# A fifth page buffer, keys and values re-placed, softmax by heads, and the convolution's root taken earlier in the second mixer of a decoder step

## The chip, the cores and the metric

The kernel runs on one core of one Trainium2 chip. The metric is the device time of one execution in microseconds (us). A measurement of this kernel tells about 0.2% from no change.

## What is computed

A two-layer decoder trunk handles 512 prompt tokens and 8 sample tokens in one pass (520 columns, model width 1024). Layer 0 is a gated convolution beside gated linear attention; layer 1, where the change lies, is forgetting attention beside a 31-tap causal convolution. Both layers end in a SwiGLU product. Cut to what matters, layer 1 is:

```python
q, k, v, f, a, gate = split(x @ w_in)            # 20 tiles of 128 columns, and f
# forgetting attention, 8 heads of 64
o_prompt = softmax(causal(q @ k.T / 8 + decay)) @ v          # 512 x 512, by blocks of 128 queries
o_sample = softmax([q @ k_past.T / 8 + decay, own]) @ [v_past, v]   # 8 tokens, 2048 past rows each, paged
# convolution module
u = a * sigmoid(gate)
y = silu(layernorm(causal_conv31(u) + bias))
out = concat(o, y) @ w_out
```

The past keys and values lie in pages of 128 rows by 8 heads by 64 (256 KB in fp32), 16 pages for each of 8 samples: 128 pages of keys and 128 of values, 67.1 MB in all, found through a page table.

## The kernel before

Each projection is a sequence of tiles: 128 output columns by 520 tokens, 48 fp32 matmul pairs over 8 blocks of the contraction and 3 terms (high by high, low by high, high by low parts of an fp32 split; `three`, line 1114). Weights come in four raw slots; ScalarE makes the rounded part (line 446), GpSimd or, from the sixth tile of this projection on, VectorE the rest (`weight_rest`, line 2434). Accumulators alternate between two pairs of PSUM banks, so tile m+2 waits until VectorE has taken tile m (`taken`, line 2266).

The second mixer's projection "cd_in" has tiles 0 to 19, written (i, j) in the code with m = 4i + j: queries (0 to 3), gate and input of the convolution in pairs (4 to 11), keys (12 to 15), values (16 to 19). Between its tiles TensorE does the sample tokens' past keys (`key_slots`, line 1521): a page slot holds 4 pages (1 MB), one batch of 16 pages is 4 slots, and 32 slots hold all keys, 32 all values. Key slots come two behind each tile from tile 6 on, the first four behind tile 5. TensorE counts every slot it has read in `pages_free`, and SyncE's queue (`page_slot`, line 379) waits for that count before it issues the slot's four transfers. There are four page buffers. SyncE is one queue in order: page slots and weight slots stand in it alternately, a weight slot waiting for an earlier one to be split (line 329).

After the last tile comes the attention over the prompt, 16 steps (line 1677), one per pair of heads and block of queries, in the order of widths 512, 128, 384, 256. In step n TensorE issues `scores(n+1)`, `turned(n)` (transposes the probabilities), two value slots (line 1628) and `outputs(n)`. Beside it VectorE takes the negative maxima of both heads in one instruction (`unit_max`, line 2443), ScalarE the exponentials, head by head, with one signal for both (`exps`, line 806), VectorE both reciprocals in one (`inverse_sum`, line 2447), ScalarE scales the probabilities (`probabilities`, line 816) and copies what was transposed (`turned_copy`, line 863). The convolution's 124 taps are VectorE instructions on 128 x 512 (`taps`, line 2386), 64 of them beside the tiles (`TAPS_BESIDE`) and 60 in the steps (`STEP_TAPS`), up to three between a maximum and its reciprocal (line 2559).

The sample tokens' softmax runs in two parts of four batches: scores copied (`score_rows_of`), transposed (`turn_scores`), decay added (`add_decay`), maximum over pages and rows (`maxima`, `maxima_turned`, `maxima_diagonal`, `maxima_cast`), shifted, exponentiated (`cached_exps`), and spread out for the value slots (`stage_p`). The forget gates' rows (`forget_gates`, line 2328, three parts) must be there before `scores(0)`.

Then "cd_out" multiplies in two halves of the contraction: attention rows first, convolution rows second (line 1698). The convolution's layer norm lies beside the first half: `conv_variance`, the root on ScalarE (`conv_deviation`, line 877, issued inside `halves_before_ln`), one reciprocal of 520 columns (line 2592), and four scalings.

```python
for n in range(STEPS):                       # TensorE, line 1677
    if n < STEPS - 1: scores(n + 1)
    turned(n)
    if 2 * n + 4 < 4 * NB: value_slot(2 * n + 4); value_slot(2 * n + 5)
    outputs(n)
```

Of the kernel before, what the change touches and what calls it, by code (L numbers as in the profile page):

```python
# [14 lines left out]
P = 128  # L15
# [33 lines left out]
CD_GROUPS = (CD_Q, CD_GATE, CD_A, CD_K, CD_V)  # L49
STEPS = 16  # L50
TAPS_BESIDE = {(1, 2): 5, (1, 3): 3, (2, 0): 7, (2, 1): 5, (2, 2): 7, (2, 3): 5, (3, 0): 2, (3, 1): 4, (3, 2): 1, (3, 3): 6, (4, 0): 6, (4, 1): 7, (4, 2): 3, (4, 3): 3}
STEP_TAPS = (5, 5, 5, 4, 5, 5, 4, 5, 4, 5, 4, 5, 4, 0, 0, 0)
CONV_AT = 13
UNIT_TILES = (3, 0, 2, 1)

# [16 lines left out]
def bass_hybrid_step(nc, A, O):  # L72
    with ExitStack() as ctx:
# [118 lines left out]
        pages = at("pages", [P, 4, 4, 512], o_k)  # L192
# [7 lines left out]
        w_f = at("w_f", [P, 32 * KD + P], o_z + CD_K * TB)  # L200
# [92 lines left out]
        page_in = [sem(f"page_in{i}") for i in range(4)]  # L293
# [27 lines left out]
        def _(sp):  # L321
# [57 lines left out]
            def page_slot(cache, ids, count):  # L379

                sp.wait_ge(pages_free, count + 1)
                s = used_slot[0] % 4
                used_slot[0] += 1
                for g in range(4):
                    sp.dma_start(pages[:, s, g, :], cache[bass.ds(ids[4 * s + g], 1)].rearrange("o p n -> p (o n)"))\  # L385
                      .then_inc(page_in[s], 16)

            used_slot = [0]

            def weights_and_keys(i, name, k):  # L390

                for j in range(4):
                    if j % 2 == 0:
                        ids = page_ids((i - 1) * 32 + 16 * (j // 2))
                    for h in range(2):
                        page_slot(A["cache_kt"], ids, (i - 1) * 8 + (2 * j + h))
                    if name == "cd_in" or j < SPLIT:
                        weight_slot(name, k, j)

            with sp.Fori(1, 4) as i:  # L400
                weights_and_keys(i, "cd_in", i + 1)
            weights_and_keys(4, "cd_out", 0)

            def values(b):
                ids = page_ids(b * PAGES)
                for s in range(4):
                    page_slot(A["cache_v"], ids, b * 4 + (32 + s))

            values(0)
            sp.wait_ge(slot_used, SPLIT + PH["cd_in"][0] + TILES_CD)  # L410
            sp.dma_start(conv_state[:], A["conv_d_state"]).then_inc(state_in, 16)
            with sp.Fori(1, NB) as b:
                values(b)
# [20 lines left out]
        def _(act):  # L434
# [354 lines left out]
            def gate_shifted(t):  # L789

                act.wait_ge(cd_scaled, 4 + t + 1)
                dst = pj2[:, CD_GATE + t, :]
                nc.scalar.activation(dst, dst, ACT.Sigmoid, bias=wgb[:, 4 + 2 * t, 1:2]).then_inc(cd_done, 1)

            def score_rows_of(part):

                act.wait_ge(pages_free, 16 * part + 20)
                act.wait_ge(kt_done, part)
                nc.scalar.activation(score_rows[:], ps[:, 5 + 2 * part, :], ACT.Copy).then_inc(ks_copied, 1)
# [6 lines left out]
            def exps(n):  # L806
                w, b = P * (UNIT_TILES[n % 4] + 1), n % 2
                act.wait_ge(neg_max, n + 1)
                if n >= 2:
                    act.wait_ge(p_turned, n - 1)  # L810
                for h2 in range(2):
                    last = nc.scalar.activation(prob[:, b, h2, 0:w], ps[:, h2, 0:w], ACT.Exp, bias=tiny[:, 2 * b + h2:2 * b + h2 + 1],
                                                accum_out=tiny[:, 4 + 2 * b + h2:5 + 2 * b + h2])
                last.then_inc(exp_done, 1)

            def probabilities(n):
                w, b = P * (UNIT_TILES[n % 4] + 1), n % 2
                act.wait_ge(r_ready, n + 1)
                for h2 in range(2):
                    last = nc.scalar.activation(prob[:, b, h2, 0:w], prob[:, b, h2, 0:w], ACT.Copy,  # L820
                                                scale=tiny[:, 8 + 2 * b + h2:9 + 2 * b + h2])
                last.then_inc(p_ready, 1)

            def at_slot(i, j):
# [12 lines left out]
                if i in (1, 2) and j % 2 == 0:  # L837
                    gate_shifted(2 * i - 2 + j // 2)
                elif i == 3:
                    shifted(3, j, 8 + j)  # L840
                elif i == 4:
                    shifted(4, j, 12 + j)
                if j == 3 and i in (2, 4):
                    score_rows_of(i // 2 - 1)
                if (i, j) == (4, 2):
                    cached_exps(0)
# [48 lines left out]
            for n in range(STEPS):  # L895
# [6 lines left out]
                if n == 3:  # L902
                    cached_exps(1)
                if n in (CONV_AT + 1, CONV_AT + 2):
                    conv_squares(n - CONV_AT - 1)
# [6 lines left out]
            def conv_norm(j):  # L912

                if j == 0:
                    conv_deviation()
                elif j == 1:
# [5 lines left out]

            halves_before_ln("cd_out", 3, conv_norm)
# [7 lines left out]
        def _(pool):  # L931
# [141 lines left out]
            pool.wait_ge(pages_free, 4 + 64)  # L1073
# [20 lines left out]
        def _(pe):  # L1094
            pe.sem_inc(slot_used, SPLIT)
            pe.sem_inc(pages_free, 4)
# [26 lines left out]
            def product(name, split=None, idx=None, ln=None, rows=x_rows, order=range(KD), behind_tile=None, behind_body=None,  # L1123
                        behind_slot=None, inside=None):
# [6 lines left out]
                def body(i, first_slots=False, behind=None):  # L1131
                    for j in range(4):
# [20 lines left out]
                        else:  # L1153
                            pe.wait_ge(acc_free[j % 2], t // 2 + i * 2 + j // 2 + 1)
                            out = [ps[:, 2 * (j % 2) + h, 0:end - HT if h else HT] for h in range(2)]
                            for nth, k in enumerate(order):
# [13 lines left out]
                                if nth == KD - 1:  # L1170
                                    mm.then_inc(slot_used, 1)
                                if first_slots and j == 3 and k == 3 and ln is not None:
# [18 lines left out]
                if behind_tile:  # L1191
                    for i in range(1, slots // 4):
                        body(i, behind=lambda j, i=i: behind_tile(i, j))
# [306 lines left out]
            def scores(n):  # L1500
# [6 lines left out]
                else:  # L1507
                    pe.wait_ge(exp_done, n)
# [8 lines left out]
                for h2 in range(2):  # L1517
                    mm = nc.tensor.matmul(ps[:, h2, P * tt:w], ident_b[:], causal_b[:], start=False, stop=True)
                mm.then_inc(s_ready, 1)

            def key_slots(i, j):

                two, b = j // 2, 2 * i + j // 2 - 2
                if (i, j) == (1, 0):
                    return
                if j % 2 == 0 or b == 0:
                    if b == 0:
                        pe.wait_ge(ln_std, 2)
                    else:
                        if b == 1:  # L1530
                            pe.wait_ge(decay_ready, 1)
                        if b == 5:
                            turn_scores(0)
                    pe.wait_ge(q_staged, b + 1)
                first, last = b % 4 == 0, b % 4 == 3
                for s in range(4) if b == 0 else (2 * (j % 2), 2 * (j % 2) + 1):
                    pe.wait_ge(page_in[s], 64 * b + 64)
                    for pair in range(4):
                        for g in range(4):
                            mm = nc.tensor.matmul(ps[32 * g:32 * g + 32, 5 + 2 * (b // 4), P * s:P * s + P],  # L1540
                                                  q_wide[:, two, 32 * pair:32 * pair + 32], pages[:, s, g, P * pair:P * pair + P],
                                                  start=first and s == 0 and pair == 0, stop=last and s == 3 and pair == 3)
                    mm.then_inc(pages_free, 1)
# [11 lines left out]
                if i == 2 and j % 2 == 0:  # L1555
                    forget_logits(two)
                elif i == 2:
                    forget_parts_added(two)
                if (i, j) == (4, 0):
                    self_scores()  # L1560
                elif (i, j) == (4, 1):
                    maxima_turned(0, 4)
                elif (i, j) == (4, 2):
                    maxima_cast(0, 4)
                    scores(0)
# [24 lines left out]
            product("cd_in", split=3 * KD, ln=1, behind_tile=key_slots)  # L1590

# [13 lines left out]
            def turned(n):  # L1605
                pe.wait_ge(p_ready, n + 1)
# [4 lines left out]
                for h2 in range(2):  # L1611
                    for c in range(UNIT_TILES[n % 4] + 1):
# [15 lines left out]
            def value_slot(u):  # L1628
# [6 lines left out]
                pe.wait_ge(page_in[s], 64 * (NB + b + 1))  # L1635
                for g in range(4):
                    mm = nc.tensor.matmul(ps[32 * g:32 * g + 32, 5 + 2 * (b // 4), :], p_blocks[:, b % 2, 4 * s + g, :],  # L1637
                                          pages[:, s, g, :], start=s == 0 and b % 4 == 0, stop=s == 3 and b % 4 == 3)
# [30 lines left out]
            value_slot(0)  # L1669
            value_slot(1)  # L1670
            turn_scores(1)
            for c in range(3):
                values_turned(c)
            value_slot(2)
            value_slot(3)
            values_turned(3)
            for n in range(STEPS):
                if n < STEPS - 1:
                    scores(n + 1)
                if n == 0:  # L1680
                    maxima_turned(1, 6)
                elif n == 1:
                    maxima_cast(1, 6)
                elif n == 5:
                    cached_sums()
                turned(n)
                if 2 * n + 4 < 4 * NB:
                    value_slot(2 * n + 4)
                    value_slot(2 * n + 5)
# [3 lines left out]
                if n in (CONV_AT, CONV_AT + 1):  # L1693
                    conv_mean(n - CONV_AT)
            value_sums(1)
# [36 lines left out]
        def _(dve):  # L1732
# [524 lines left out]
            def tile_of(m):  # L2257

                if m // 4 in (1, 2):
                    t = (m - 4) // 2  # L2260
# [15 lines left out]
            def of_rows(m):  # L2276
# [5 lines left out]
                if m // 4 in (1, 2) and m % 2:  # L2282
# [30 lines left out]
            def stage_query(b):  # L2313

                dve.wait_ge(pages_free, b * 4)
# [449 lines left out]
```

## Time and profile before

| what | value |
|---|---|
| median of 3 runs | 1339.43 us (1338.85 to 1341.08) |
| the profiled execution's own time | 1338.81 us |
| its span, first to last instruction | 1337.0 us |
| TensorE busy | 1309.9 us, 98% |
| VectorE / ScalarE / GpSimd busy | 784.6 / 452.2 / 545.0 us |
| mean granted clock of TensorE | 0.995 |

The profile shows one execution. A window's busy time says how much of a stretch an engine worked; a wait names the instruction that ended it; a chain follows the work that ended last backwards. In this profile "cd_in" ends near 783 us, the 16 steps run to about 884 us, and "cd_out" follows.

### The profile page before, as it was taken

How to read it: one execution, taken by the hardware profiler on the slowest of the kernel's cores; microseconds unless marked ns; L12 is line 12 of the kernel's file. 1: busy time of each engine (PE TensorE's matmuls, PEld its weight loads, DVE VectorE, ACT ScalarE, POOL GpSimd, SP SyncE). 2: the span in 40 equal slices, each digit the busy share in tenths (PEclk: the TensorE clock that was granted, in tenths of full speed). 3: DMA queues.
4: the chain of work that ended last, by engine and by line, in shares of the span. 5: the costliest groups of instructions: out<-in, count | busy, mean ns of one | idle time of the engine just before them, and what ended most of it. 6: DMA issues, size and time to landing. Idle time of an engine off the chain costs nothing.

```text
span 1337.0 us, 28496 instructions
## 1 busy us (share of the span) xinstructions
PE 1309.9 (98%) x11612; PEld 1242.0 (93%) x11612; DVE 784.6 (59%) x1011; ACT 452.2 (34%) x600; POOL 545.0 (41%) x245
## 2 busy tenths in 40 slices
PE   9999999999999999999999988899999999999997
PEld 8999999999999999999999963489999999999996
DVE  2465768787655553223888968757787554440045
ACT  3521243443332232222424235554443323321123
POOL 3434333466655564334200020013465565564353
PEclk9999999999999999999999989999999999999998
DMA  7222232233333232222699989942233222332211
GB/s 261 92 70 74 79 93 72 69 111 82 97 97 94 83 122 87 96 86 64 231 357 317 310 292 404 396 157 82 79 95 94 82 91 94 94 114 87 87 44 64
DMA packets 84572, 180.53 MB, mean 135 GB/s; under 512 B 25993, under 2 KB 26122, under 8 KB 83986
## 3 DMA queue, kind: packets, MB, share of 16 engines
q1 hardware_dynamic: 83810, 175.57, 40.1%
q0 software_dynamic: 688, 3.92, 0.9%
q8 instruction: 54, 0.88, 0.3%
q14 instruction: 20, 0.16, 0.0%
HBM read 173.40 MB, written 6.05 MB: 134 GB/s over the span
## 4 chain that ended last, share of the span: by engine, by line
PE 92%; SPq 3%; DMA 2%; DVE 2%; issue 1%; ACT 0%; ACTq 0%; DVEq 0%
PE ps L1119 83%; SPq L385 2%; PE ps L1540 2%; DMA pages<-in_cache_v 1%; PE ps L1275 1%; PE ps L1637 1%; DMA x<-in_xt 0%; PE ps L1241 0%; PE ps L1511 0%; PE ps L1418 0%; DVE pj L2595 0%; PE ps L1658 0%; SPq L375 0%; PE ps L1624 0%; PE ps L1331 0%
## 5 line engine op out<-in xcount | busy, mean ns | idle before, releaser
L934 POOL TENSOR_TENSOR wl<-raw,wh 128x1024 fp32r<-128x1024 f32 (+1 forms) x163 | 451.6, 2771 | 499.9 <-ACT wh L446 494.3
L1119 PE MATMUL ps<-xh,wh 128*128 128x260 f32 x2112 | 433.5, 286 | 1.8 <-DVE xl L1927 1.4
L1119 PE MATMUL ps<-xl,wh 128*128 128x260 f32 x2112 | 428.0, 284 | 0.0
L1119 PE MATMUL ps<-xh,wl 128*128 128x260 f32 x2112 | 426.6, 284 | 0.0
L446 ACT ACTIVATE wh<-raw 128x1024 fp32r<-128x1024 f32 (+1 forms) x178 | 198.9, 1117 | 526.1 <-PE ps L1119 526.0
L1119 PEld LDWEIGHTS ps<-xh,wh 128*128 128x128 f32 x2112 | 329.4, 189 | 8.5 <-issue 5.0
L1119 PEld LDWEIGHTS ps<-xl,wh 128*128 128x128 f32 x2112 | 328.8, 189 | 0.0
L1119 PEld LDWEIGHTS ps<-xh,wl 128*128 128x128 f32 x2112 | 327.5, 189 | 0.0
L1119 PE MATMUL ps<-hh,wh 128*128 128x260 f32 x704 | 142.1, 283 | 0.0
L1119 PE MATMUL ps<-hh,wl 128*128 128x260 f32 x704 | 141.5, 282 | 0.0
L1119 PE MATMUL ps<-hl,wh 128*128 128x260 f32 x704 | 141.3, 282 | 0.0
L1955 DVE SCALAR_TENSOR_TENSOR hid_t<-hid_t,wgb,gate_t 128x520 f32<-128x520 f32 x42 | 113.4, 2701 | 2.3 <-ACT gate_t L601 0.9
L1885 DVE COPY wgb<-ps 128x2 f32<-128x2 f32 x88 | 13.9, 158 | 169.5 <-PE ps L1119 169.4
L1119 PEld LDWEIGHTS ps<-hl,wh 128*128 128x128 f32 x704 | 108.6, 188 | 0.0
L1119 PEld LDWEIGHTS ps<-hh,wh 128*128 128x128 f32 x704 | 108.4, 188 | 0.1
L1119 PEld LDWEIGHTS ps<-hh,wl 128*128 128x128 f32 x704 | 108.3, 188 | 0.0
L2398 DVE SCALAR_TENSOR_TENSOR pj<-upad_flat,par,pj 128x512 f32<-128x512 f32 x120 | 83.9, 743 | 0.6
L989 POOL TENSOR_TENSOR hl<-hid_t,hh 128x520 f32 (+1 forms) x42 | 56.4, 1343 | 59.5 <-ACT hh L605 59.5
L605 ACT ACTIVATE hh<-hid_t 128x520 fp32r<-128x520 f32 (+1 forms) x42 | 26.8, 639 | 146.6 <-DVE hid_t L1955 146.6
L1769 DVE SCALAR_TENSOR_TENSOR x<-x,ps 128x520 f32<-128x520 f32 x8 | 5.6, 696 | 97.1 <-PE ps L1119 97.1
L1807 DVE SCALAR_TENSOR_TENSOR x<-x,ps 128x520 f32<-128x520 f32 x8 | 5.6, 696 | 84.1 <-PE ps L1119 84.1
L1751 DVE COPY pj<-ps 128x520 f32<-128x520 f32 x24 | 16.7, 698 | 63.7 <-PE ps L1119 63.6
(364 smaller groups left out, 1449.5 us busy)
## 6 DMA issues: line engine op xcount, KB each, us to landing
raw<-in_w_f_in SPq DMA_DIRECT2D x88, 512.0 KB, 3.6
pages<-in_cache_kt SPq DMA_DIRECT2D x128, 256.0 KB, 4.3
pages<-in_cache_v SPq DMA_DIRECT2D x128, 256.0 KB, 4.7
raw<-in_w_f_out SPq DMA_DIRECT2D x32, 704.0 KB, 4.1
raw<-in_w_ab_in SPq DMA_DIRECT2D x23, 512.0 KB, 3.6
raw<-in_w_cd_in SPq DMA_DIRECT2D x20, 512.0 KB, 5.2
raw<-in_w_ab_out SPq DMA_DIRECT2D x8, 512.0 KB, 3.5
raw<-in_w_cd_out SPq DMA_DIRECT2D x8, 512.0 KB, 6.4
```

Source lines behind the costliest of these rows:

```text
L385: sp.dma_start(pages[:, s, g, :], cache[bass.ds(ids[4 * s + g], 1)].rearrange("o p n -> p (o n)"))\
L446: nc.scalar.activation(wh[:, j % SPLIT, 0:b * P], raw[:, j, 0:b * P], ACT.Copy).then_inc(w_rounded, 1)
L605: nc.scalar.activation(hh[:, bass.ds(m, 1), :].rearrange("p o n -> p (o n)"), (up_0 if first else hid_t)[:], ACT.Copy)\
L934: nc.gpsimd.tensor_tensor(wl[:, j % SPLIT, 0:b * P], raw[:, j, 0:b * P], wh[:, j % SPLIT, 0:b * P].bitcast(F32), ALU.subtract).then_inc(w_ ...
L989: nc.gpsimd.tensor_tensor(hl[:, bass.ds(m, 1), :].rearrange("p o n -> p (o n)"), src[:], hh[:, bass.ds(m, 1), :].rearrange("p o n -> p (o ...
L1119: mm = nc.tensor.matmul(out[h], w[:, slot, block_at * P:block_at * P + P], rows[k][:, HT * h:end if h else HT], start=start and a, stop=st ...
L1275: mm = nc.tensor.matmul(out, rows, rows.rearrange("p (n b) -> p n b", b=2 * half)[:, :, half:], start=True, stop=True)
L1540: mm = nc.tensor.matmul(ps[32 * g:32 * g + 32, 5 + 2 * (b // 4), P * s:P * s + P], q_wide[:, two, 32 * pair:32 * pair + 32], pages[:, s, g ...
L1751: V.tensor_copy(dst[:, bass.ds(m, 1), :].rearrange("p o (h n) -> p (o h) n", h=2), acc(j))\
L1885: V.tensor_copy(wgb[:, at, :], ps[:, 2 * j + 1, HT:HT + 2]).then_inc(wgb_ready, 1)
L1955: V.scalar_tensor_tensor(out=up[:], in0=up[:], scalar=wgb[:, at, 1:2], in1=gate[:], op0=ALU.add, op1=ALU.mult)\
L2398: ins = V.scalar_tensor_tensor(out=out, in0=upad[:, t, j:j + TP], scalar=wd[:, t, j:j + 1], in1=out, op0=ALU.mult, op1=ALU.add)
```

## The change

- A fifth page buffer: it lies in the rows of the values' projection until that is needed (up to slot 33, counted over all 64), and from the next use on in raw weight slots 2 and 3, for which SyncE waits until all tiles of cd_in are split. The forget gates' weights move to the unused end of a slot of `wl`. SyncE's loops over pages become straight code, with a list of how many page slots stand ahead of each weight slot.
- The order of tiles becomes queries, two gate/input pairs, keys, two pairs, values. Gates are shifted and multiplied accordingly (sigmoid at i = 1 and i = 3).
- Four key slots lie inside tile 5 (after 6 of its 8 blocks), the others two or three behind each of tiles 6 to 15; two value slots lie behind each of tiles 16 to 19, and 24 are left for the steps.
- The first half of the sample softmax comes some four tiles earlier, the second part's `turn_scores`, `add_decay`, `maxima` and `maxima_turned` move from the steps to tiles 17 to 19; `forget_gates(2)` moves to tile 16.
- Maxima, their signals, reciprocals and probabilities go head by head.
- 73 taps beside the tiles, 3 ahead of the steps, 48 in the first 12 steps, one or two between a maximum and a reciprocal.
- The end: `conv_mean` ahead of `outputs`, `value_sums(1)` and the sample outputs inside step 15, ScalarE's root right behind the split of the attention rows, the reciprocal by halves.

```diff
+CD_GROUPS = (CD_Q, CD_GATE, CD_K, CD_GATE, CD_V)
+TAPS_BESIDE = {(1, 2): 6, (1, 3): 5, (2, 0): 7, (2, 1): 7, (2, 2): 7, (2, 3): 7, (3, 0): 4, (3, 1): 3, (3, 2): 5, (3, 3): 4, (4, 0): 2, (4, 1): 8, (4, 2): 4, (4, 3): 4}
+TAPS_AHEAD = 3
+STEP_TAPS = (4, 4, 4, 4, 4, 4, 4, 4, 4, 4, 4, 4, 0, 0, 0, 0)
+KEYS_WITHIN = 4
+KEYS_BEHIND = {6: 2, 7: 3, 8: 3, 9: 2, 10: 3, 11: 3, 12: 3, 13: 3, 14: 3, 15: 3}
+VALUES_BEHIND = {16: 2, 17: 2, 18: 2, 19: 2}
+STEP_VALUES = (2, 2, 1, 2, 1, 1, 1, 2, 2, 2, 1, 2, 2, 2, 0, 0)
+PAGE_SLOT = [(u + (u > LAST_IN_ROWS)) % 5 for u in range(64)]
+PAGES_ASKED = (2, 2, 1, 4, 2, 3, 3, 2, 3, 3, 3, 3, 3, 2)
...
+            def page_slots(first, behind):
+                for u in range(first, behind):
+                    if u % 4 == 0:
+                        of_batch[0] = page_ids(u // 4 % NB * PAGES)
...
+                    if page_of(u) is pages[5]:
+                        sp.wait_ge(w_rest, PH["cd_in"][0] + TILES_CD)
+                    sp.wait_ge(pages_free, used_when_free(u))
...
+            for m in range(TILES_CD - 8 + SPLIT):
+                page_slots(issued, issued + PAGES_ASKED[m])
+                issued += PAGES_ASKED[m]
+                weight_slot("cd_in" if m < TILES_CD - 8 else "cd_out", 2 + m // 4 if m < TILES_CD - 8 else 0, m % 4)
...
             def exps(n):
-                act.wait_ge(neg_max, n + 1)
                 for h2 in range(2):
+                    act.wait_ge(neg_max, 2 * n + h2 + 1)
...
+            def unit_max(n):
+                for h2 in range(2):
+                    at_ = 2 * (n % 2) + h2
+                    dve.wait_ge(s_ready, 2 * n + h2 + 1)
+                    V.tensor_reduce(tiny[:, at_:at_ + 1], ps[:, h2, 0:P * (UNIT_TILES[n % 4] + 1)], AX, ALU.max, negate=True).then_inc(neg_max, 1)
...
+            product("cd_in", split=3 * KD, ln=1, behind_tile=key_slots, within=within_tile)
+            used = sum(VALUES_BEHIND.values())
             for c in range(3):
                 values_turned(c)
-            value_slot(2)
-            value_slot(3)
+            value_slot(used)
             values_turned(3)
+            maxima_cast(1, 6)
...
+                    elif (i, j) == (4, 0):
+                        forget_gates(2)
...
+                    if (i, j) == (4, 2):
+                        stage_p(2)
                         unit_max(0)
+                        add_decay(1)
+                        maxima(1)
+                    elif (i, j) == (4, 3):
+                        maxima_diagonal(1, 6)
+                        stage_p(3)
...
+                left = STEP_TAPS[n]
+                for h2 in range(2):
+                    beside = min(left, 2 if n % 4 == 0 and h2 == 0 else 1)
+                    taps(beside, 4)
+                    left -= beside
+                    if n < STEPS - 1:
+                        inverse_sum(n + 1, h2)
+                taps(left, 4)
...
+            for h in range(2):
+                first_half("cd_out", h)
+                if h == 0:
+                    dve.wait_ge(cv_std, 1)
+                link(V.reciprocal(rstd[:, cols(h)], rstd[:, cols(h)]))
```

## Rows read from the trace of the kernel before

**Rows 1.** The page's first part: busy time and share of the span.

```profile
PE 1309.9 (98%) x11612; PEld 1242.0 (93%) x11612; DVE 784.6 (59%) x1011; ACT 452.2 (34%) x600; POOL 545.0 (41%) x245
```

**Rows 2.** Windows: us, PE, PEld, DVE, ACT, POOL busy, granted clock, DMA share, GB/s.

```profile
735.00:783.00 48.00, 48.00 (x631) 45.06 (x633) 44.47 (x78) 10.09 (x12) 0.53 (x1) 1.00 0.88 299
783.00:805.00 22.00, 17.74 (x182) 9.74 (x185) 11.71 (x20) 9.29 (x20) 9.14 (x10) 0.84 0.90 319
805.00:884.00 79.00, 70.14 (x578) 33.97 (x578) 58.06 (x119) 45.14 (x109) 1.68 (x3) 1.00 0.98 378
884.00:932.00 48.00, 47.00 (x387) 46.34 (x385) 35.84 (x42) 20.78 (x27) 16.86 (x7) 1.00 0.24 70
```

**Rows 3.** TensorE's waits over the whole span: us in total, times, longest.

```profile
PE ps L1637 <- DMA pages<-in_cache_v: 6.2, 7, 3.2
PE ps L1613 <- ACT prob L820: 4.9, 6, 1.0
PE ps L1624 <- ACT prob_t L868: 1.7, 2, 0.9
...
PE ps L1119 <- DVE x L1833: 1.0, 1, 1.0
```

**Rows 4.** Windows of one us, TensorE alone: us, PE busy, granted clock, DMA share, GB/s.

```profile
793.00:794.00 1.00, 0.09 (x4) 0.63 1.00 402
...
799.00:800.00 1.00, 1.00 (x6) 0.50 1.05 404
```

**Rows 5.** Timeline of TensorE from the last tile's end; its idle time before, in brackets.

```profile
782.96 1.96 PE L1540 MATMUL ps<-pages,q_wide 128*32 128x128 f32 x64
784.73 1.90 PE L1637 MATMUL ps<-pages,p_blocks 128*32 128x512 f32 x16
...
787.16 1.47 PE L1602 MATMUL ps<-con,pj 128*128 128x128 f32 x12
...
793.91 1.93 PE L1637 MATMUL ps<-pages,p_blocks 128*32 128x512 f32 x8 [3.24 <-DMA pages<-in_cache_v]
```

**Rows 6.** The chain that ended last, one tile of cd_in.

```profile
676.85 6.02 PE ps L1119 x48
```

**Rows 7.** SyncE's queue: its waits between 625 and 890 us.

```profile
SPq L385 <- PE ps L1540: 37.9, 15, 7.4
```

**Rows 8.** SyncE's timeline, the last seven batches of values, 28 slots.

```profile
791.03 72.55 SPq L385 DMA_DIRECT2D pages<-in_cache_v  x112
```

**Rows 9.** A window of 8 us in cd_in, columns as in rows 2.

```profile
758.00:766.00 8.00, 8.00 (x117) 7.60 (x113) 7.86 (x15) 1.59 (x3) 0.00 (x0) 1.00 1.02 356
```

**Rows 10.** Timeline of VectorE: first and last of `forget_gates(2)`, 9 instructions.

```profile
744.15 0.48 DVE L2347 MEMSET frow<- 128x512 f32 x1
...
748.89 1.00 DVE L2356 TENSOR_SCALAR right_rows<-frow,con 128x512 bf16<-128x512 f32 x2
```

**Rows 11.** Timeline of VectorE: tile 19, and two maxima in the steps.

```profile
783.26 0.76 DVE L2273 SCALAR_TENSOR_TENSOR pj<-mean,wgb,ps 128x520 f32<-128x520 f32 x1
...
784.67 1.22 DVE L2440 TENSOR_TENSOR wl<-raw,wh 128x1024 fp32r<-128x1024 f32 x1
785.80 2.07 DVE L2398 SCALAR_TENSOR_TENSOR pj<-upad_flat,par,pj 128x512 f32<-128x512 f32 x3
787.79 0.16 DVE L2450 RECIPROCAL tiny<-tiny 128x2 f32<-128x2 f32 x1
...
809.44 0.68 DVE L2445 TENSOR_REDUCE tiny<-ps 128x2 f32<-128x512 f32 x1
...
815.47 1.22 DVE L2445 TENSOR_REDUCE tiny<-ps 128x2 f32<-128x1024 f32 x1 [1.91 <-PE ps L1518]
```

**Rows 12.** Timeline of ScalarE behind tile 19.

```profile
785.41 0.72 ACT L787 ACTIVATE pj<-pj,wgb 128x520 f32<-128x520 f32 x1
...
787.98 1.33 ACT L820 ACTIVATE prob<-prob,tiny 128x512 f32<-128x512 f32 x2 [1.36 <-DVE tiny L2450]
789.22 1.55 ACT L861 ACTIVATE vtok<-ps 128x512 f32<-128x512 f32 x3
```

More of the change, by code:

```diff
@@ L191, in bass_hybrid_step, with page_of, page_landed, used_when_free @@
         assert (4 * U_ROW + TS) * 4 <= 4 * TB + 384
-        pages = at("pages", [P, 4, 4, 512], o_k)
+        page_at = [o_k, o_k + 8192, o_k + 16384, o_k + 24576, o_z + CD_V * TB, o_w + 2 * SLOT * 4]
+        pages = [at(f"pages{n}", [P, 4, 512], o) for n, o in enumerate(page_at)]
+        def page_of(u):
+            return pages[5 if u > LAST_IN_ROWS and PAGE_SLOT[u] == 4 else PAGE_SLOT[u]]
+        def page_landed(u):
+            return 64 * (sum(PAGE_SLOT[v] == PAGE_SLOT[u] for v in range(u)) + 1)
+        def used_when_free(u):
+            return 1 + max([v + 1 for v in range(u) if PAGE_SLOT[v] == PAGE_SLOT[u]], default=0)
         o_d = o_k + 32768
@@ L292, in bass_hybrid_step @@
         later_in = sem("later_in")
-        page_in = [sem(f"page_in{i}") for i in range(4)]
+        page_in = [sem(f"page_in{i}") for i in range(5)]
         lf_in = sem("lf_in")
@@ L377, in page_ids @@
                     skip_runtime_bounds_check_because=CLAMPED)[1]
[L379 to L409, printed above, removed]
+            def page_slots(first, behind):
+                for u in range(first, behind):
+                    if u % 4 == 0:
+                        of_batch[0] = page_ids(u // 4 % NB * PAGES)
+                    cache = A["cache_kt"] if u < 4 * NB else A["cache_v"]
+                    if page_of(u) is pages[5]:
+                        sp.wait_ge(w_rest, PH["cd_in"][0] + TILES_CD)
+                    sp.wait_ge(pages_free, used_when_free(u))
+                    for g in range(4):
+                        sp.dma_start(page_of(u)[:, g, :], cache[bass.ds(of_batch[0][4 * (u % 4) + g], 1)].rearrange("o p n -> p (o n)"))\
+                          .then_inc(page_in[PAGE_SLOT[u]], 16)
@@ L1517, in scores @@
                 for h2 in range(2):
-                    mm = nc.tensor.matmul(ps[:, h2, P * tt:w], ident_b[:], causal_b[:], start=False, stop=True)
-                mm.then_inc(s_ready, 1)
+                    nc.tensor.matmul(ps[:, h2, P * tt:w], ident_b[:], causal_b[:], start=False, stop=True).then_inc(s_ready, 1)
             def key_slots(i, j):
[L1523 to L1543, printed above, removed]
+                m = 4 * i + j
+                if m == 12:
+                    turn_scores(0)
+                if m == 14:
+                    self_scores()
+                first = KEYS_WITHIN + sum(KEYS_BEHIND.get(t, 0) for t in range(m))
+                for u in range(first, first + KEYS_BEHIND.get(m, 0)):
+                    key_slot(u)
+                first = sum(VALUES_BEHIND.get(t, 0) for t in range(m))
+                for u in range(first, first + VALUES_BEHIND.get(m, 0)):
+                    value_slot(u)
                 if (i, j) == (1, 1):
@@ L2281, in of_rows @@
                                              op0=ALU.mult, op1=ALU.mult)
[L2282 removed]
+                if m // 4 in (1, 3) and m % 2:
                     link(ins)
@@ L2388, in taps @@
                 for _ in range(count):
-                    t = min(range(tiles), key=lambda t: (tapped[t], t))
+                    left = [t for t in range(tiles) if tapped[t] < CF_TAPS]
+                    if not left:
+                        return
+                    t = min(left, key=lambda t: (tap_of[t], t))
                     j = tapped[t]
-                    if j == CF_TAPS:
-                        return
                     out = pj2[:, CD_GATE + t, 0:TP]
```

274 lines of the change are left out of this document (146 added, 128 removed).

## The prediction

> **What bounds the kernel now.** I read the page's shares first: TensorE is busy 98% of the span [rows 1], so a gain can only come out of TensorE's idle time or of work that it does at a low clock. The windows by stage say where that is [rows 2]. During the tiles (735 to 783) TensorE is busy 48.00 of 48 us. From 783 to 805 it is idle for 22.00 - 17.74 = 4.3 us and its granted clock is 0.84. In the steps (805 to 884) it is idle for 79.00 - 70.14 = 8.9 us; in cd_out for 1.0 us. The reader should see that DMA is near full in the steps (0.98, 378 GB/s) and not in the tiles (0.88, 299 GB/s).
>
> TensorE's waits name the causes [rows 3]: 6.2 us for pages of values, 4.9 us for scaled probabilities, 1.7 us for the copy of the transposed ones, and 1.0 us for a residual in cd_out that stands behind a reciprocal on VectorE. Of the 6.2 us, 3.2 are one wait that ends at 793.9 [rows 5]; there the clock falls from full to 0.50 and stays so until 800 [rows 4], the lower of its two levels (1.2 of 2.4 GHz). Some 6.2 us of work lie in that stretch, half of them lost: 3.1 us. All that can be won is therefore 4.3 + 3.1 + 8.9 + 1.0 = 17.3 us. The matmuls themselves are the same before and after.
>
> **The change part by part.** The sum is made against the profiled execution, 1338.8 us (span 1337.0 and 1.8 around it), 0.6 below the median.
>
> Values and keys in the tiles. A key slot takes 1.96 / 2 and a value slot 1.90 / 2, about 0.95 us [rows 5]; a tile 6.0 [rows 6]. Eight value slots leave the stretch behind the last tile: 7.6 us of TensorE's work go to tiles 16 to 19, at no cost in themselves. What covers this is that pages arrive. A slot landed every 72.55 / 28 = 2.6 us where nothing else held the queue [rows 8]; a weight slot is half of that. From the keys behind tile 7 to the last key behind tile 15 TensorE needs 8 tiles and 22 slots and some 3 us of small products, 48 + 21 + 3 = 72 us. DMA must bring 21 page slots of 1.05 MB and 7 weight slots of 0.52 MB in it, 25.7 MB. At the pace of rows 8 that takes 64 us; at the slowest window of the tiles that shows a full DMA, 356 GB/s [rows 9], 72 us; at the mean of the tiles, 299 GB/s [rows 2], 86 us. I take the fast end, so no wait, because in the tiles SyncE stood 37.9 us waiting for TensorE to free a slot [rows 7]: the low mean is a queue held back, which a fifth buffer loosens. The bounds are 0 and 14 us. In the steps DMA has only 24 slots less the five landed to bring, 49 us for some 70, so it waits for TensorE; the page waits there go.
>
> SyncE's queue. It is the same 256 page transfers; a weight slot waits for the tile four earlier to be split, which comes when TensorE ends the tile two earlier still, just when page slots come free, so neither holds up the other. Slot 38 waits for tile 19 to be split, behind tile 17; its reader stands behind tile 19, eight us later. Straight code in place of loops I cost at nothing: 0.65 us a transfer [rows 8] is DMA's pace, not the queue's. GpSimd's four transfers of outputs move with what they wait for; nobody waits for them before cd_out.
>
> ScalarE has the sigmoids of the last two gates behind the exponentials and loads tables again; it is busy 10.1 of 48 us in the tiles [rows 2], which hides it.
>
> VectorE beside the tiles is the tight one, 44.5 of 48 us [rows 2]. A tap is 2.07 / 3 = 0.69, taking a tile, scaling and splitting about 2.8 [rows 11], `forget_gates(2)` 5.7 from its first to its last instruction [rows 10]. Tile 16 now has 2.8 + 5.7 + 2 taps = 9.9, tile 17 2.8 + 8 taps = 8.3, and taking tile 18 adds 0.9: 19.1 us from tile 16's end. TensorE gets there, to `scores(0)`, after four value slots, `turn_scores`, two tiles and two slots more: about 18.0. `scores(0)` needs tile 18's banks, so it waits: 1 us lost, between 0 and 2.
>
> Behind tile 19 two waits remain that are set by other engines, counted from its end. `values_turned` needs the last values' bias, ready at 3.1 [rows 12]; TensorE has two value slots and a transpose, 2.1 us, so 1.0 is lost (before, four slots and `turn_scores` covered it). The first reciprocal came 4.8 after the tile's end [rows 11]; now a fourth tap, `maxima_diagonal` (0.5) and a staging (0.3) go ahead, and a second reciprocal: 6.6. Then ScalarE scales two heads, 1.33, and copies the first values, 0.5 [rows 12], so the fourth `values_turned` can start at 8.7. TensorE is through with three `values_turned` (1.5) and one slot at 5.6 and loses 3.1 there. That is the same length as the wait that pulled the clock down before, so I take the 3.1 us of low clock again. In all 1.0 + 3.1 + 3.1 = 7.2, against 4.3 + 3.1 = 7.4 before. With the wait at `scores(0)`: 0.8 worse.
>
> The steps. Before, three taps (2.07) stand between a maximum and its reciprocal [rows 11], and the waits for probabilities are at most 1.0 each [rows 3]. Now one or two taps stand there, which brings the reciprocal 0.7 to 1.4 earlier; head 0's exponentials start after a maximum of 0.68 in place of 1.22 [rows 11], 0.5 earlier; turning starts when head 0 is scaled. Against it, steps have 1.5 value slots in place of 2, 0.5 us less cover. The sum is 0.7 or more in favour per step, near the waits: they go. The wait for the copy grows where one slot is left. I leave 2.0 us of idle time (bounds 0 and 6): 8.9 - 2.0 = 6.9 won.
>
> By heads VectorE has two maxima and two reciprocals for one: 2 x 0.68 - 1.22 + 0.16 = 0.3 per unit [rows 11], 4.5 us over 15. Its cover is VectorE's slack, 58.1 busy of 79 [rows 2], and nine taps fewer (6.2 us). The Trainium skill, VectorE: DVE Perf Modes, in its section on the TRN2 errata, speaks against such splitting: each instruction pays a fixed latency, so tiles of 512 elements or more are advised. The excess of 0.14 for a halved maximum agrees; were it on the chain, it would be the third rival.
>
> The end. `conv_mean` now covers the wait for a copy, and the root comes before the first residual: 1.0 us won in cd_out [rows 3], where TensorE has no other idle time [rows 2].
>
> **Sum:** -6.9 + 0.8 - 1.0 = -7.1 us, so 1331.7 for the profiled execution and 1332.3 against the median.
>
> **Rivals.**
> 1. The clock holds behind tile 19, because the wait is split in two or shorter by a little: 3.1 us less, 1329.2. For it: one such wait, 1.0 us, comes earlier here. Against: 3.2 us sufficed before [rows 4, 5].
> 2. Slower: transfers keep the tiles' mean pace, 299 GB/s. It decides behind tiles 10 to 15: below about 356 GB/s keys come late, and at 299 the last is 14 us late. The wait at `scores(0)` (1 us) then vanishes: -7.1 + 14 - 1 = +5.9, 1345.3. Against: full windows there [rows 9] are at 356.
> 3. The reciprocals and maxima end the steps: VectorE's 4.5 us lie on the chain, 1336.8. Against: its idle time there [rows 2].
> 4. The change does not do what it says: the fifth buffer stays empty, since SyncE's one queue stands at a weight slot while pages are free. Then value pages are awaited as before inside the steps, some 2 of the 6.2 us plus 3 for eight slots asked earlier: 1337.3.
>
> **Numbers.** Forecast 0.46; rival 1 0.26; rival 3 0.14; rival 4 0.07; rival 2 0.07. The range goes from rival 1 with no wait at `scores(0)` and none in the steps, 1329.2 - 3.0 = 1326.2, to 1338.0, just above rivals 3 and 4. It leaves out rival 2 and the tails. About 0.2% (2.7 us) can be told from no change, so faster means below 1336.8: forecast, rival 1 and half of rivals 3 and 4, 0.83; same, the other half, 0.10; slower, rival 2, 0.07.
>
> **What would show it.** Right: page waits gone from the steps, an idle stretch of some 3 us before the fourth `values_turned` with a low clock behind it, a wait of 1 us at `scores(0)`, under 3 us of idle time in the steps, none at the residual in cd_out. Wrong: key slots waiting for pages in tiles 10 to 15, VectorE as the releaser throughout the steps, or no idle stretch behind tile 19 at all, which would leave 12 to 15 us of gain.

## The result and the profile after

The changed kernel takes 1325.66 us (median of 4 executions, 1324.88 to 1326.27), the kernel before on the same chip 1340.26. The ratio is 0.989, 95% interval 0.9878 to 0.9902: faster by 14.6 us, where 7.1 had been forecast. The median lies 0.5 us below the range. The profiled execution took 1326.27 us (span 1324.4), 12.5 less than that of before.

The page of after, its span and its first part, answers to [rows 1]:

```profile
span 1324.4 us, 28416 instructions
...
PE 1306.4 (99%) x11612; PEld 1242.3 (94%) x11612; DVE 786.1 (59%) x1044; ACT 454.4 (34%) x602; POOL 544.2 (41%) x245
```

The busy time of TensorE fell as well, by 3.5 us from 1309.9 to 1306.4, though it does the same matmuls. The low clock accounts for 1.4 of it (below); 2.1 are left, the first sign that the idle rows were not the whole price. The windows by stage of after, columns as in [rows 2]:

```profile
735.00:793.00 58.00, 57.09 (x681) 48.50 (x679) 51.33 (x91) 13.35 (x17) 1.26 (x2) 1.00 0.94 339
793.00:815.00 22.00, 18.41 (x149) 9.31 (x145) 18.23 (x41) 12.97 (x32) 8.16 (x10) 0.92 0.93 324
815.00:870.00 55.00, 53.81 (x467) 28.14 (x466) 43.40 (x108) 36.43 (x90) 1.68 (x3) 1.00 0.94 344
870.00:920.00 50.00, 49.86 (x402) 49.09 (x401) 38.55 (x48) 23.83 (x32) 16.86 (x7) 1.00 0.34 107
```

In the tiles DMA moves 339 GB/s in place of 299; from 815 to 870, most of the steps, TensorE is idle for 1.2 of 55 us. What is left stands behind tile 19. TensorE's waits over the whole span of after, as in [rows 3]:

```profile
PE ps L1631 <- ACT vtok L876: 2.4, 1, 2.4
...
PE ps L1631 <- ACT pj L802: 1.2, 1, 1.2
PE ps L1527 <- DVE pj L2300: 0.9, 1, 0.9
...
PE ps L1695 <- ACT squares_d L889: 0.6, 1, 0.6
PE ps L1527 <- ACT prob L827: 0.2, 1, 0.2
PE ps L1666 <- DMA pages<-in_cache_v: 0.2, 1, 0.2
```

Pages (6.2 us), scaled probabilities (4.9), the copy of the transposed ones (1.7) and the residual of cd_out (1.0) are gone or down to 0.2. The three upper lines are the waits that the prediction named: values' copies, values' bias, and `scores(0)` behind tile 18's banks. TensorE's timeline of after, from tile 19's end, answers to [rows 5]; the last line is cd_out's first matmul, at 884.18 before:

```profile
791.20 1.92 PE L1666 MATMUL ps<-pages,p_blocks 128*32 128x512 f32 x16
...
794.52 1.50 PE L1631 MATMUL ps<-con,pj 128*128 128x128 f32 x12 [1.18 <-ACT pj L802]
795.96 1.06 PE L1666 MATMUL ps<-pages,p_blocks 128*32 128x512 f32 x8
799.42 0.66 PE L1631 MATMUL ps<-con,pj 128*128 128x128 f32 x4 [2.40 <-ACT vtok L876]
...
872.74 0.59 PE L1133 MATMUL ps<-fox_hi,wh 128*128 128x260 f32 x2
```

The tiles end 8.2 us later than before (782.96), since eight slots of pages went into them, and cd_out starts 11.4 us earlier. VectorE's timeline shows what stands ahead of the reciprocals (the order that the prediction worked out):

```profile
794.05 2.73 DVE L2428 SCALAR_TENSOR_TENSOR pj<-upad_flat,par,pj 128x512 f32<-128x512 f32 x4
796.70 0.27 DVE L2444 TENSOR_REDUCE small_c<-ps 32x1 f32<-32x128 f32 x1
...
797.38 0.20 DVE L2482 RECIPROCAL tiny<-tiny 128x1 f32<-128x1 f32 x2
```

The reciprocals end at 797.58, 6.4 us behind the tile (6.6 forecast). SyncE's queue between 625 and 890 us answers to [rows 7]:

```profile
SPq L415 <- PE ps L1593: 18.4, 10, 4.0
...
SPq L415 <- DVE wl L2470: 6.5, 1, 6.5
```

It now waits 18.4 us for key slots to be read, 37.9 before. That row alone doesn't show a queue set free: up to the end of the tiles all of the queue's waits together come to 54.7 us, 54.6 before, since others came, above all 10.4 us for VectorE's split of the weights (6.5 of them ahead of the first page that goes into raw slots 2 and 3). What shows that DMA had room in the tiles is the rate, 339 GB/s. One-us windows behind the wait of 2.40 us, as in [rows 4] but with all engines' busy times, clock third from the end:

```profile
800.00:801.00 1.00, 1.00 (x10) 0.72 (x10) 0.56 (x1) 0.82 (x2) 1.00 (x1) 0.88 1.01 371
801.00:802.00 1.00, 1.00 (x8) 1.00 (x7) 0.86 (x4) 0.00 (x0) 1.00 (x2) 0.50 0.93 313
...
803.00:804.00 1.00, 1.00 (x9) 0.34 (x12) 0.23 (x1) 0.88 (x1) 1.00 (x1) 0.50 1.11 424
804.00:805.00 1.00, 1.00 (x16) 0.19 (x8) 0.48 (x2) 1.00 (x6) 0.92 (x2) 0.92 0.43 162
```

The clock is at its lower level for 3.4 us, from 800.8 to 804.2, and costs 1.7 us (0.12 + 3 x 0.5 + 0.08), not 3.1.

### The profile page after: what moved, and what is told of

The parts are those of the page before. It is cut to its first block, busy times and chain, and to the rows that moved or that the text cites. A ratio compares the mean times of both kernels' runs of the same rounds, so it can differ in the third digit from the quotient of the medians.

```text
span 1324.4 us, 28416 instructions
## 1 busy us (share of the span) xinstructions
PE 1306.4 (99%) x11612; PEld 1242.3 (94%) x11612; DVE 786.1 (59%) x1044; ACT 454.4 (34%) x602; POOL 544.2 (41%) x245
## 4 chain that ended last, share of the span: by engine, by line
PE 95%; DVE 3%; DMA 1%; ACT 1%; issue 0%; SPq 0%; ACTq 0%; DVEq 0%
PE ps L1133 84%; PE ps L1593 2%; PE ps L1666 1%; PE ps L1291 1%; PE ps L1527 1%; DVE pj L2428 1%; PE ps L1642 1%; PE ps L1653 1%; DMA pages<-in_cache_v 0%; DMA x<-in_xt 0%; PE ps L1257 0%; PE ps L1434 0%; PE ps L1695 0%; PE ps L1347 0%; DVE x L1949 0%
```

## The experiments

Twelve runs followed, in three groups: ten further kernels, one of them twice, and the changed kernel again. Each ran beside the kernel before on its chip (medians of 1339.8 to 1340.8 us).

**The parts of the change.** `pages_alone` is the change with maxima, signals and reciprocals for both heads at once and three taps ahead of the reciprocal, as before:

```diff
-                    act.wait_ge(neg_max, 2 * n + h2 + 1)
+                    if h2 == 0:
+                        act.wait_ge(neg_max, n + 1)
...
-                    beside = min(left, 2 if n % 4 == 0 and h2 == 0 else 1)
+                    beside = min(left, 3 if h2 == 0 else 0)
```

> The changed kernel with the softmax as before: maxima, reciprocals and signals for both heads at once, and up to three taps between a maximum and its reciprocal; pages and their places stay changed. Theory (neither part alone is enough, since a step has two waits and the shorter one only hides behind the longer): TensorE's page waits stay gone, but its waits for probabilities and copies come back and are larger than the 6.6 us of before, 7 to 11 us, because a step has half a value slot (0.5 us) less to cover them; time 1333 to 1336. Rival (the pages are the whole gain): within 2 us of the change, 1326 to 1328.

Measured: 1334.06, ratio 0.9949 (0.9932 to 0.9965), 6.6 us better than before. `softmax_alone` is the other half: the kernel before, by heads, with one or two taps ahead of a reciprocal (the same lines the other way round).

> The kernel before with the softmax by heads alone, and one or two taps between a maximum and a reciprocal; four buffers, pages and their places as before. Theory (the steps of before are bound by the pages, 28 slots in 72.6 us at 404 GB/s): probability waits fall from 4.9 to under 1.5 us, page waits grow by about as much, to 9 to 12 us; time 1337 to 1340, no change that can be told. Rival (the softmax chain is what the steps wait for): some 6 us faster than before, 1333 to 1334.

Measured: 1341.1, ratio 1.0005 (0.9994 to 1.0015): no change. TensorE's waits of `pages_alone`:

```profile
PE ps L1647 <- ACT prob L837: 7.0, 7, 1.6
```

and of `softmax_alone`:

```profile
PE ps L1634 <- DMA pages<-in_cache_v: 12.0, 14, 2.1
PE ps L1621 <- ACT prob_t L866: 1.7, 2, 0.9
```

In the first the pages' waits are gone and those for probabilities grow from 4.9 to 7.0; in the second it is the other way round, 4.9 vanish and the pages' grow from 6.2 to 12.0. The second shows that the waits for probabilities had covered waiting for pages; in the first the steps also have fewer value slots, so its growth alone doesn't show the reverse. Alone the parts give 6.6 and 0 us, together 14.6: only with the pages in time does the faster softmax buy anything here.

Two more kernels split the softmax. `heads_joint` has joint heads but the taps as the change places them; `taps_three` goes by heads with three taps ahead (each is one of the two hunks above).

> The changed kernel with one maximum, one reciprocal and one signal for both heads, but with the taps placed as in the change (one or two between). It tells the heads from the taps. Theory (both count): the chain is 0.5 us longer at the maximum and 0.5 at the exponentials, so waits for probabilities of 2 to 5 us in the steps; 1328 to 1331. Rival (the taps' place is all of it): under 1 us of such waits, 1325.5 to 1327.

> The change by heads, but three taps ahead of both reciprocals, as before the change. Theory: the taps' place is what ends the waits for probabilities; with three taps ahead they come back at 4 to 7 us in the steps, 1330 to 1333. Rival: the signals by heads end them, wherever the taps stand; then under 2 us of these waits and 1326 to 1327.

Measured: `heads_joint` 1331.73 (0.9934, 0.9918 to 0.9951), `taps_three` 1332.10 (0.9933, 0.9919 to 0.9947). Against the kernel before on their chips they gain 8.9 and 8.7 us, `pages_alone` 6.6 and the change 14.6: with the pages in place each of the two gives some 2 us, both together 8.0. So neither theory for `taps_three` holds alone: the time is that of the first, but the waits are fewer than it said. TensorE's waits of `heads_joint`:

```profile
PE ps L1647 <- ACT prob L837: 3.8, 7, 0.8
...
PE ps L1531 <- ACT prob L828: 1.1, 4, 0.3
```

and of `taps_three`:

```profile
PE ps L1642 <- ACT prob L834: 2.5, 5, 0.7
```

2.5 us of idle time can't account for the 6.7 us by which `taps_three` lies above the change. Two things do; both come below (what idle rows leave out of a wait, and the clock).

**The fifth buffer.** `four_buffers` keeps the whole change but the buffer:

```diff
-PAGE_SLOT = [(u + (u > LAST_IN_ROWS)) % 5 for u in range(64)]
+PAGE_SLOT = [u % 4 for u in range(64)]
```

> The changed kernel with four page buffers in place of five; the order of the requests is the same. Theory (the fifth buffer is what keeps the queue fed while three key slots stand behind a tile): key slots behind tiles 10 to 15 wait for pages, 3 to 8 us in all; 1329 to 1334. Rival (the fifth buffer lies empty, or the pace of the transfers alone decides): within 1 us of the change.

Measured: 1336.73, ratio 0.997 (0.9959 to 0.9981), slower than the 1334 at most that was expected. So 11 of the 14.6 us need the buffer. Its TensorE waits:

```profile
PE ps L1593 <- DMA pages<-in_cache_kt: 5.2, 4, 2.2
PE ps L1666 <- DMA pages<-in_cache_v: 2.4, 3, 1.3
```

The keys, which stand closer in the tiles than before the change, now wait for their pages there; neither the kernel before nor the changed one has such a row. DMA moves 338 GB/s in its tiles from 735 us on, so the higher rate there doesn't need the fifth buffer; what the buffer takes away is TensorE's waiting.

**The root.** `root_as_before` undoes the end alone (`conv_deviation` back inside `halves_before_ln`, one reciprocal of 520 columns behind the third residual).

> The changed kernel with the convolution's root, the reciprocal of 520 columns and the four scalings where they were before. Theory (1.0 us of the gain): the wait of 1.0 us before the fourth residual in cd_out comes back, 1326 to 1327.5. Rival (it was hidden): no change.

Measured: 1329.29 (1327.19 to 1330.71), ratio 0.9921 (0.9904 to 0.9937). The wait is back, as forecast:

```profile
PE ps L1134 <- DVE x L1861: 1.0, 1, 1.0
```

In its trace the rest of the difference to after is 1.4 us more idle time in the first 120 us, which no edit touches, less the low clock, which this execution doesn't have. The medians differ by 3.6, and the profiled execution is the fastest of its four; of that difference only 1.0 is shown.

**The waits behind tile 19.** Three edits, each for one wait. `first_reciprocal` takes the reciprocals of step 0 ahead of tile 19's taps:

```diff
+                    if (i, j) == (4, 3):
+                        for h2 in range(2):
+                            inverse_sum(0, h2)
...
-            for h2 in range(2):
-                inverse_sum(0, h2)
             taps(TAPS_AHEAD, 4)
```

> The changed kernel with the first unit's two reciprocals moved ahead of the four taps beside tile 19 (they stood behind the taps, a maximum and a staging). Theory (VectorE's order behind tile 19 holds up the first probabilities, they hold up ScalarE's copies of the values, and TensorE waits 2.4 us for these, which pulls its clock down): that wait goes, the clock stays full from 793 to 815, 2.4 + 1.6 = 4 us less, 1321 to 1323. Rival (another chain ends at the same place, the copies or the transposed maxima): under 1 us of change, 1325 to 1326.

Measured: 1324.65, ratio 0.9882 (0.9866 to 0.9899). The 2.4 us and the low clock are gone; 1.0 us for scaled probabilities came in the steps, and the wait for exponentials grew from 0.2 to 0.7. The time lies 1.0 us below the change's on another chip, where 4 had been expected. `taps_earlier` moves two taps from tile 17 to tile 15, for the wait at `scores(0)`:

```diff
-(3, 3): 4, (4, 0): 2, (4, 1): 8,
+(3, 3): 6, (4, 0): 2, (4, 1): 6,
```

> The changed kernel with two taps moved from beside tile 17 to beside tile 15, where VectorE stood idle for 1.6 us. Theory (VectorE is late at tile 18's accumulators because of forget gates and taps beside tiles 16 and 17): the wait of 0.9 us before the first scores goes, 1324.5 to 1325.5. Rival (the time comes back behind tile 19, where ScalarE and VectorE set the pace from the end of the tile): no less, as the tile ends earlier and all that hangs on it with it, so the gain should be whole; if it is not, something not tied to that tile ends those waits.

Measured: 1326.92, ratio 0.9897 (0.988 to 0.9913). The 0.9 us are gone and the time isn't: in this trace the clock is at its lower level from 798.8 to 805.6 about the unchanged wait of 2.40 us, twice as long as in after. The four executions lie between 1325.25 and 1328.16; only one was looked into. `three_waits` has both, and a value slot ahead of `values_turned`:

```diff
-            for c in range(3):
+            value_slot(used)
+            for c in range(4):
                 values_turned(c)
-            value_slot(used)
-            values_turned(3)
```

> Both of these, and the value slot behind tile 19 ahead of the transposes of the values in place of among them. Theory: the waits of 0.9, 1.2 and 2.4 us and the low clock go, 5 to 6 us less than the change, 1319.5 to 1321. Rival (the parts don't add, the slot's pages come late or another wait takes over): 1322 or more.

Measured: 1324.45 (1323.57 to 1327.34), ratio 0.9888 (0.9872 to 0.9905): too near the change to decide, and far from the 1321 at most that was expected. So it ran once more beside the change itself, with a further kernel, `five_waits`, which takes `maxima_diagonal(1, 6)` ahead of tile 19's taps too and in step 0 leaves one tap ahead of the first reciprocal in place of two:

> The change itself once more, beside its variants on one chip. Theory: 1325.7, and of the wait of 2.4 us behind tile 19 the clock takes something between 0 and 1.6 us, differing from execution to execution. Rival: the drop to 0.50 for some 3 us is fixed by the wait, then this trace shows it again just as long.

> The three edits behind tile 19 together, beside the change itself on the same chip. Theory: waits of 3.6 us and the low clock go, some 1.5 us of other waits come: 1.5 to 3 us below the change. Rival: what the waits behind tile 19 cost is taken again by the steps; then within 0.5 us of the change.

> three_waits with two more edits: the second part's small maximum ahead of tile 19's taps, and one tap in place of two ahead of the first reciprocal in step 0. Theory: its waits of 0.6 for the maximum and 1.5 for the probabilities of step 1 go, 1 to 2 us below three_waits, about 1322.5. Rival: the copies of the values come later in ScalarE's queue and take it back: the same as three_waits.

Measured on one chip: the change 1325.43 (1324.79 to 1326.20), `three_waits_2` 1323.63 (1323.46 to 1323.72), `five_waits` 1325.17 (1323.58 to 1325.99). The second beats both kernels: 1.8 us below the change with no execution in common, ratio 0.9873 to before (0.9858 to 0.9888). Of its eight executions in both rounds one, at 1327.34, is slower than the change. TensorE's waits of `three_waits_2` in the second mixer:

```profile
PE ps L1642 <- ACT prob L834: 1.2, 1, 1.2
...
PE ps L1527 <- ACT prob L827: 0.7, 2, 0.4
PE ps L1612 <- DVE small_b L2444: 0.6, 1, 0.6
PE ps L1695 <- ACT squares_d L889: 0.6, 1, 0.6
PE ps L1631 <- ACT pj L802: 0.2, 1, 0.2
```

`five_waits` took the third of these away and left 0.2 us of the first, and its theory failed all the same. Its waits:

```profile
PE ps L1527 <- ACT prob L827: 2.0, 3, 1.2
...
PE ps L1133 <- DVE gate_t L1913: 0.7, 1, 0.7
```

and VectorE's timeline of it around step 2, two taps ahead of the maxima of step 3:

```profile
801.42 1.38 DVE L2427 SCALAR_TENSOR_TENSOR pj<-upad_flat,par,pj 128x512 f32<-128x512 f32 x2
...
806.03 2.83 DVE L2427 SCALAR_TENSOR_TENSOR pj<-upad_flat,par,pj 128x512 f32<-128x512 f32 x2
808.78 0.74 DVE L2476 TENSOR_REDUCE tiny<-ps 128x1 f32<-128x256 f32 x2
```

TensorE came some 1.8 us earlier to the scores of step 4, and there it waits 1.2 us for exponentials whose maximum stood behind two taps. Their place is one reason, their length another: they take 2.83 us, two others 1.38, and 1.4 us less would have covered the wait. GpSimd works on the sample tokens' convolution state at that time (805.50 to 809.92). Where GpSimd is idle a tap takes 0.67 to 0.77 us (720 to 860 us, ten traces), beside this work anything from 0.69 to 1.64. That the one slows the other is not shown: no run moves GpSimd's work. At cd_out's start it is level with `three_waits_2` (870.05 and 870.11); the other 1.5 us of its span are lost behind that, in code that no edit touches.

## What a wait costs, and what the clock takes

**A wait costs more than its idle time.** In the timeline a matmul that follows the one before it at once starts before that one's end; one that has to wait can't. TensorE of the changed kernel (`change_again`), where nothing is awaited:

```profile
809.90 0.28 PE L1534 MATMUL ps<-causal_b,ident_b 128*128 128x128 bf16 x2
810.02 0.98 PE L1642 MATMUL ps<-con,prob 128*128 128x128 f32 x6
```

and the same place in `taps_three`:

```profile
812.92 0.28 PE L1534 MATMUL ps<-causal_b,ident_b 128*128 128x128 bf16 x2
813.54 0.96 PE L1642 MATMUL ps<-con,prob 128*128 128x128 f32 x6 [0.34 <-ACT prob L834]
```

From start to start it is 0.12 us, with the wait 0.62: 0.50 lost, of which 0.34 show as idle. The rest, 0.16 us, is in no row of idle time: the row counts from the end of the matmul ahead, which the profile models, and without a wait the next one would have started 0.16 us before that end. A wait shorter than that doesn't show at all. The same between two value slots, from the kernel before:

```profile
810.22 1.07 PE L1637 MATMUL ps<-pages,p_blocks 128*32 128x512 f32 x8
811.96 1.07 PE L1637 MATMUL ps<-pages,p_blocks 128*32 128x512 f32 x8 [0.68 <-DMA pages<-in_cache_v]
812.96 0.88 PE L1624 MATMUL ps<-prob_t,vtok 128*64 128x128 f32 x12
```

and unbroken, from the changed kernel:

```profile
806.83 1.92 PE L1666 MATMUL ps<-pages,p_blocks 128*32 128x512 f32 x16
808.68 0.44 PE L1653 MATMUL ps<-prob_t,vtok 128*64 128x128 f32 x4
```

Two slots take 1.85 us, broken 2.74: 0.68 of idle time and 0.21 more. Nor is it a price of starting again: the page landed at 811.92, and the slot starts at 811.96. At all six waits for probabilities of the kernel before the comparison gives 0.16 or 0.17 us, at its five page waits between two slots 0.21 or 0.22. It had six waits for probabilities and seven for pages [rows 3]: 6 x 0.16 + 7 x 0.21 = 2.4 us as an estimate; after has one of the second kind in the steps, and three others behind tile 18. The busy times of the two whole traces say about the same: 2.1 us less, once the clock is taken off. The trace of `taps_three` bears it out over a whole stretch: from the scores of step 2 to cd_out it needs 4.3 us more than the changed kernel (70.3 and 66.0) for 2.5 us more idle time (3.3 and 0.8). Compared start by start, all of it lies at the transposes of six steps: five with a wait shown (0.16 more than shown at each), one that loses 0.29 us and shows none, and 0.11 to 0.15 us inside the transposes of five. The Trainium skill, TensorE: Matmul & The Clock Gate, section Single matmul latency, gives a bf16 matmul that stands alone some 166 ns on top of its columns at full clock. For the fp32 matmuls here 0.16 agrees with it, and 0.21 lies above.

**The clock falls behind the same wait, or not.** `change_again` is the changed kernel, and its trace has the same wait. Its timeline:

```profile
791.58 1.92 PE L1666 MATMUL ps<-pages,p_blocks 128*32 128x512 f32 x16
...
799.80 0.66 PE L1631 MATMUL ps<-con,pj 128*128 128x128 f32 x4 [2.39 <-ACT vtok L876]
```

and its windows behind it, columns as in the windows of after:

```profile
800.00:801.00 1.00, 1.00 (x10) 0.79 (x8) 0.18 (x1) 1.00 (x3) 1.00 (x1) 1.00 1.08 389
801.00:802.00 1.00, 1.00 (x14) 0.81 (x13) 0.98 (x4) 0.20 (x1) 1.00 (x1) 1.00 1.03 371
```

The clock stays at full. From tile 19's end to cd_out it needs 79.73 us, after's first trace 81.54: the low stretch cost 1.8 us. Eight traces have this wait of 2.4 us. Those of `heads_joint` and `root_as_before` show no drop either, those of after and `four_buffers` 3.4 us of low clock, which begin 1.3 and 2.2 us behind the wait's end, those of `taps_earlier` and `taps_three` 6.8 us, which begin inside the wait; `pages_alone` has none there, but 3.4 us from 813.1 on, behind a wait of 1.56 us. The eight executions of the changed kernel, in both rounds, fall in two groups as well: four took 1324.8 to 1325.1 us at a mean granted clock of 0.998, four 1326.0 to 1326.3 at 0.996 or 0.997. In `taps_three` the low clock is what was still missing: from the end of the wait to the scores of step 2 it needs 8.4 us, the changed kernel 5.5. The Trainium skill, TensorE: Matmul & The Clock Gate, part 1 on the HAM clock gate, says that the gate's watch on the engine runs free of the kernel, so that the point at which it turns varies. These runs agree that it varies; why, none of them shows.

## Why the prediction was wrong

The sign was right, and the three waits and the low clock that were to remain from tile 18 on are where they were put; the sum was 5.5 us too small between the two profiled executions, which differ by 12.5 us. The medians differ by 14.6: the profiled execution of before lay 1.4 us below its median, that of after, the slowest of its four, 0.6 above.

In the table a time lost is positive, a time won negative.

| term | forecast | measured |
|---|---|---|
| wait for the values' bias | 1.0 | 1.2 |
| wait for the values' copies | 3.1 | 2.4 |
| `scores(0)` | 1.0 | 0.9 |
| low clock behind tile 19 | 3.1 | 1.7, or none |
| idle time left in the steps | 2.0 | 1.0 |
| residual of cd_out | -1.0 | -1.0 |
| waiting that no idle row shows | not priced | some -2.0 |

- **The step that failed: "All that can be won is therefore 4.3 + 3.1 + 8.9 + 1.0 = 17.3 us. The matmuls themselves are the same before and after."** A wait was priced at its idle time. Thirteen waits also cost some 2.4 us that no idle row shows (0.16 or 0.21 us each), and with fewer waits TensorE's busy time fell by 2.1 us beyond what the clock gave back. This is the largest of the errors.
- **"I take the 3.1 us of low clock again"** made a constant of what is a draw: 0, 1.7 or 3 us for the same wait. Rival 1, with 0.26, is what the trace of `change_again` shows.
- **"I leave 2.0 us of idle time (bounds 0 and 6)"**: 1.0 was left, within the bounds.
- These three and the 0.7 us less at the copies (with 0.2 more at the bias and 0.1 less at `scores(0)`) give 2.0 + 1.4 + 1.0 + 0.6 = 5.0 of the 5.5 us. The remaining 0.5 is about what the first 120 us differ by (TensorE busy there 117.11 and 117.74 us), which no edit touches. Of the 0.7 us 0.3 is a slip in the prediction: 6.6 + 1.33 + 0.5 make 8.4 and not 8.7.
- **Pages arrive: right.** No key slot waits for a page with five buffers; that DMA can go faster in the tiles than its mean there is shown by 339 GB/s. Rival 2 fell. The reason given, the queue's 37.9 us, is shown only in part: that row halved, but the queue's waits in all did not fall.
- **Rival 4, the buffer without effect, at 1337.3**: `four_buffers` has 1336.73, and this nearness is luck. The rival put 5.0 us on the lack of the buffer, on top of a forecast that was itself too high; measured against the change it is 11.1, and most of the waiting is at the keys, in the tiles, and not at the values.
- **Rival 3, VectorE on the chain:** in the steps of after the only wait that stands behind a maximum is 0.2 us long, and none stands behind a reciprocal. The price of the heads was too high too: a pair of maxima takes 1.29 us where the joint one took 1.22 [rows 11], 0.07 more and not 0.14. The Trainium skill's section on the TRN2 errata (VectorE: DVE Perf Modes), which the prediction draws on, gives its advice for operands in SBUF; the maxima read PSUM.
- **The steps' two parts were costed as one sum.** The runs show why that was right by luck: when the waits for probabilities go alone, those for pages grow, so the 4.9 us could be won only together with the 6.2.

What isn't settled: the 3.6 us between the medians of `root_as_before` and the change, of which 1.0 is seen; why TensorE's idle times behind cd_out, in code that no edit touches, differ between executions (`five_waits`); and what decides whether the clock falls. None was tried further.

## What to carry to other kernels

Price a wait at its idle time plus about 0.2 us for each of its occurrences, and look at starts, not only at idle rows: many short waits cost more than they show. Where waits for two sources alternate in one loop, removing one alone may buy nothing; cost them together, and test them together. A clock drop behind a wait of 2.4 us was a chance here, not a constant, so give it a spread, and remove the wait rather than count on it.

## What the runs showed that was not expected

About a wait of 2.4 us behind a busy stretch TensorE's clock was at its lower level for 0, 3.4 or 6.8 us in different executions, and differently in two executions of the same program (spans 1324.4 and 1323.0 us). A matmul chain broken by a wait costs 0.16 us more (128 columns) to 0.21 us more (512 columns) than the idle time shown. One wait inside the tiles, 0.9 us at `scores(0)`, went without the time becoming shorter (`taps_earlier`): in its trace the clock took back more. And a tap on VectorE, 0.67 to 0.77 us elsewhere, took up to 1.64 us while GpSimd worked.
